# q's inverse RMS moved into the softmax scale, k's RMS on its own, and a new order of the mixing stage in a two-layer decoder

### What does this kernel compute?

```python
h = rmsnorm(x, mix_norm[l])
c_q, c_kv, k_pe, q_s, k_s, v_s = jnp.split(h @ w_in[l], split_idx, axis=-1)
# latent attention, 4 heads: 128 columns without and 64 with rotation
q_a = (rmsnorm(c_q, ...) @ mla_w_q_b[l]).reshape(B, S, 4, 192)
kv_a = (rmsnorm(c_kv, ...) @ mla_w_kv_b[l]).reshape(B, S, 4, 256)
k_nope, v_a = kv_a[..., :128], kv_a[..., 128:]
k_a = jnp.concatenate([k_nope, broadcast(k_pe)], axis=-1)
q_a = rmsnorm(q_a, mla_q_norm[l])        # per head, over 192
k_a = rmsnorm(k_a, mla_k_norm[l])
# the last 64 columns of q_a and k_a are rotated
out_a = dense_causal_attention(q_a, k_a, v_a, 192 ** -0.5)
# sliding window (SWA): 8 query heads, 2 key heads of 64, with a sink
q_b = apply_rope(rmsnorm(q_s, swa_q_norm[l]), cos, sin)
k_b = apply_rope(rmsnorm(k_s, swa_k_norm[l]), cos, sin)
out_b = sliding_window_sink_attention(q_b, k_b, v_b, swa_sinks[l], 64 ** -0.5)
mixed = jnp.concatenate([rmsnorm(out_a, ...), rmsnorm(out_b, ...)], axis=-1)
x = x + mixed @ w_o[l]
```

### What does the change do?

It makes q from the unscaled product and puts q's inverse RMS into the scale of the exponential and into the shift; the factor 1/192 or 1/64 of the mean is folded with the softmax scale, so that the constants for epsilon change. The window's gain vectors are multiplied into rotary tables, once per layer, on POOL. k's inverse RMS is computed apart and earlier. The squares of q's rotary part go from DVE to ACT. Block 1's projection is made bank by bank, the latent bank first. The five transposes of q and k are placed one by one, and each half of the output norm has its own inverse RMS and its own turn. The diff, cut to its core:

```diff
 GpSimd
-                for t in range(TB):
-                    latent(l, t)
-                    window(l, t)
-                    mla(l, t)
+                rope_tables(l)
+                ...
+                latent(l, 0)
+                window(l, 0)
+                latent(l, 1)
+                latent_keys(l, 0)
+                latent_queries(l, 0)
+                window(l, 1)
+                latent_keys(l, 1)
+                latent_queries(l, 1)
+            def latent_keys(l, t):
+                rs = rs_m[:, t, 4:8]
+                pool.wait_ge(kv_squares_done, l * TB + (t + 1))
+                step(pool.tensor_tensor(rs, ss_part[:, t, 4:8], ss_pe[:, t, :].to_broadcast([P, 4]), ALU.add))
+                rstd(rs, rs, consts[:, 1, 0:4], k_rstd)
 ScalarE
+            def kv_squares(l, t):
+                act.wait_ge(kv_done, l * TB + (t + 1))
+                for c in range(MH):
+                    sq = act.activation(work[:, 3, c * NOPE:(c + 1) * NOPE], A[t][:, 0, c * NOPE:(c + 1) * NOPE],
+                                        ACT.Square, scale=MLA_QK ** -0.5, accum_out=ss_part[:, t, MH + c:MH + c + 1])
+                sq.then_inc(kv_squares_done, 1)
+                if t == 1:
+                    act.activation(v_mla[:, t, :], A[t][:, 1, :], ACT.Copy).then_inc(v_copied, 1)
+            def q_nope_copy(l, t):
+                act.wait_ge(mla_done, l * TB + (t + 1))
+                act.activation(qkn[:, CQN:CQN + 4, :], heads(UV[t][:, 0, :], MH), ACT.Copy).then_inc(q_nope_copied, 1)
+            def q_squares(l, t):
+                for c in range(MH):
+                    act.activation(attn[:, c * NOPE:(c + 1) * NOPE], UV[t][:, 0, c * NOPE:(c + 1) * NOPE],
+                                   ACT.Square, accum_out=ss_part[:, t, c:c + 1])
+                act.wait_ge(q_rope_read, l * TB + (t + 1))
+                junk = qkn[:, CKR:CKR + 2, :].rearrange("p a b -> p (a b)")
+                for c in range(MH):
+                    sq = act.activation(junk[:, c * ROPE:(c + 1) * ROPE], UV[t][:, 1, c * ROPE:(c + 1) * ROPE],
+                                        ACT.Square, accum_out=ss_part[:, t, 8 + c:9 + c])
+                sq.then_inc(q_squares_done, 1)
@@ softmax
-                                          scale=MLA_SCALE if latent_heads else SWA_SCALE,
+                                          bias=shift[:, b % 2, j:j + 1], scale=query_rstd(t, b)[:, j:j + 1],
@@ the list of work, from block 0's latents to the first softmaxes
+                latent_squares(l, 0)
+                swa_copies(l, 0)
+                tail_copies(l, 0)
                 latent_high(l, 0)
-                mla_parts(l, 0)
+                latent_squares(l, 1)
+                kv_squares(l, 0)
+                q_nope_copy(l, 0)
+                latent_high(l, 1)
+                q_squares(l, 0)
                 ...
+                swa_copies(l, 1)
+                keep_q_nope(l, 0)
+                keep_k_nope(l, 0)
+                tail_copies(l, 1)
+                keep_swa_q(l, 0)
+                keep_swa_k(l, 0)
+                kv_squares(l, 1)
+                split(mix + 6, 0)
                 softmax(l, 0, 0)
+                q_nope_copy(l, 1)
+                probs_copy(l, 0, 0)
                 softmax(l, 0, 1)
-                probs_copy(l, 0, 0)
-                mla_parts(l, 1)
+                q_squares(l, 1)
                 probs_copy(l, 0, 1)
+                keep_q_nope(l, 1)
+                split(mix + 6, 1)
                 softmax(l, 0, 2)
 VectorE
+            def latent_keys(l, t):
+                dve.wait_ge(k_rstd, l * TB + (t + 1))
+                dve.tensor_tensor(qkn[:, CKN:CKN + 4, :], heads(A[t][:, 0, :], MH), spread(rs_m[:, t, 4:8], NOPE),
+                                  ALU.mult).then_inc(k_nope_ready, 1)
@@ the list of work
                 latent_norm(l, 0)
                 window_sums(l, 0)
+                window_queries(l, 0)
                 latent_lo(l, 0)
-                window_norm(l, 0)
-                mla_sums(l, 0)
-                mla_norm(l, 0)
+                window_keys(l, 0)
+                kpe_rotate(l, 0)
                 latent_norm(l, 1)
+                query_rope(l, 0)
+                value_copy(l, 0)
+                latent_lo(l, 1)
+                latent_keys(l, 0)
                 window_sums(l, 1)
+                keep_rope(l, 0)
+                window_queries(l, 1)
+                window_keys(l, 1)
+                kpe_rotate(l, 1)
                 maxima(l, 0, 0)
+                split(mix + 6, 0)
                 maxima(l, 0, 1)
+                query_rope(l, 1)
+                latent_keys(l, 1)
+                ...
 TensorE
-                input_main(l, 1, range(0, 2))
+                input_main(l, 1, range(0, 4), [0])
                 transpose_latent(l, 0)
-                input_main(l, 1, range(2, 4))
-                latent_products(l, 0)
-                input_main(l, 1, range(4, KD))
+                input_main(l, 1, range(4, KD), [0])
+                kv_products(l, 0)
+                q_nope_products(l, 0)
+                q_rope_products(l, 0)
+                input_main(l, 1, range(0, 5), [1])
+                transpose_latent(l, 1)
+                input_main(l, 1, range(5, KD), [1])
+                transpose_q_nope(l, 0)
+                transpose_k_nope(l, 0)
+                transpose_swa_q(l, 0)
+                transpose_rope(l, 0)
                 input_tail(l, 1)
-                transpose_qk(l, 0, 0, 5)
-                transpose_latent(l, 1)
+                transpose_swa_k(l, 0)
+                kv_products(l, 1)
                 scores(l, 0, 0)
+                q_nope_products(l, 1)
                 scores(l, 0, 1)
-                latent_products(l, 1)
+                q_rope_products(l, 1)
                 transpose_probs(l, 0, 0)
                 scores(l, 0, 2).then_inc(unit_freed, 2)
                 values(l, 0, 0)
+                transpose_q_nope(l, 1)
                 transpose_probs(l, 0, 1)
                 scores(l, 0, 3)
                 values(l, 0, 1)
+                transpose_k_nope(l, 1)
                 transpose_probs(l, 0, 2)
+                transpose_swa_q(l, 1)
                 values(l, 0, 2)
-                transpose_qk(l, 1, 0, 3)
+                transpose_rope(l, 1)
                 transpose_probs(l, 0, 3)
-                transpose_qk(l, 1, 3, 5)
+                transpose_swa_k(l, 1)
                 values(l, 0, 3)
+                transpose_norm(l, 2, 0, range(4))
                 scores(l, 1, 0)
                 scores(l, 1, 1)
+                output_chunk(l, 0, 0)
                 ...
+                    if b == 4:
+                        transpose_norm(l, 2, 1, range(4))
                     values(l, 1, b)
-                for k in range(4, KD - 1):
+                for k in range(6, KD):
                     output_chunk(l, 0, k)
-                transpose_norm(l, 2, 1)
-                output_chunk(l, 0, KD - 1)
-                for k in range(KD):
+                output_chunk(l, 1, 0)
+                transpose_norm(l, 2, 1, range(4, KD))
+                for k in range(1, KD):
                     output_chunk(l, 1, k)
```

More of the change, by code:

```diff
@@ L138, in hybrid_trunk @@
         rot = sb("rot", [P, 2 * 640])
-        rot_in, rot_tmp = rot[:, 0:640], rot[:, 640:1280]
+        rot_tmp = rot[:, 640:1280]
+        swa_q_cos, swa_q_sin, swa_k_cos, swa_k_sin = (heads(rot[:, j * P:(j + 1) * P], TB) for j in range(4))
         attn = sb("attn", [P, D])
-        kpe_g = attn[:, D - ROPE:D]
         kpe = heads(attn[:, 512:512 + TB * ROPE], TB)
+        kpe_sq = heads(attn[:, 640:640 + TB * ROPE], TB)
+        kpe_g, kpe_t, kpe_r = (attn[:, D - j * ROPE:D - (j - 1) * ROPE] for j in (3, 2, 1))
         xg = xn
@@ L238, in hybrid_trunk @@
         swa_used = sem("swa_used")
+        swa_k_ready = sem("swa_k_ready")
+        kv_done = sem("kv_done")
         mla_done = sem("mla_done")
[L240 to L246, removed]
+        kv_squares_done = sem("kv_squares_done")
+        q_squares_done = sem("q_squares_done")
+        k_rstd = sem("k_rstd")
+        q_rstd = sem("q_rstd")
+        v_copied = sem("v_copied")
+        q_nope_copied = sem("q_nope_copied")
+        q_rope_read = sem("q_rope_read")
+        q_rope_ready = sem("q_rope_ready")
+        k_nope_ready = sem("k_nope_ready")
+        k_rope_ready = sem("k_rope_ready")
+        q_nope_psum = sem("q_nope_psum")
+        k_nope_psum = sem("k_nope_psum")
+        swa_q_psum = sem("swa_q_psum")
+        rope_psum = sem("rope_psum")
+        swa_k_psum = sem("swa_k_psum")
+        q_nope_kept = sem("q_nope_kept")
+        k_nope_kept = sem("k_nope_kept")
+        swa_q_kept = sem("swa_q_kept")
+        rope_kept = sem("rope_kept")
+        swa_k_kept = sem("swa_k_kept")
+        swa_q_ready = sem("swa_q_ready")
+        tables_ready = sem("tables_ready")
         scores_done = sem("scores_done")
@@ L374, in norm_rstd @@
                 if k == 2:
```

(133 more changed lines are left out.)

267 lines of the change are left out of this document (135 added, 132 removed).

### Where does the old version spend its time?

One profiled execution on the slowest core, in us unless ns is written; L12 is line 12 of the kernel. 1 busy time (PEld: TensorE's weight loads), 2 busy tenths in 40 slices (PEclk: granted clock), 3 DMA queues, 4 the chain that ended last, 5 costly groups with the idle time before them and its releaser, 6 DMA issues. The chain is left out here.

```text
span 973.8 us, 14632 instructions
## 1 busy us (share of the span) xinstructions
PE 953.0 (98%) x5000; PEld 799.2 (82%) x5000; DVE 639.5 (66%) x941; ACT 527.7 (54%) x1018; POOL 58.9 (6%) x100
## 2 busy tenths in 40 slices
PE   7999999999899999999999999999989999999998
PEld 5888888888577888888878888888866778888887
DVE  5766666677766766666676666667774666666663
ACT  6655555564665555555555555555564655555552
POOL 3000000032111000000010000001320100000000
PEclk9999999999999999999999999999996999999999
DMA  8755555550054755555556555555301447555541
GB/s 300 240 194 193 186 185 189 193 195 2 22 168 157 251 187 190 193 194 187 179 163 227 187 193 194 186 187 183 114 1 44 156 146 240 194 194 186 184 168 44
DMA packets 45812, 165.41 MB, mean 170 GB/s; under 512 B 5296, under 2 KB 5296, under 8 KB 45776
## 3 DMA queue, kind: packets, MB, share of 16 engines
q1 hardware_dynamic: 44496, 160.98, 49.5%
q0 software_dynamic: 992, 3.42, 1.0%
q10 hardware_dynamic: 288, 0.54, 0.1%
HBM read 163.86 MB, written 1.05 MB: 169 GB/s over the span
## 5 line engine op out<-in xcount | busy, mean ns | idle before, releaser
L733 DVE TENSOR_TENSOR wlo<-raw,whi 128x1024 fp32r<-128x1024 f32 x304 | 370.5, 1224 | 132.5 <-ACT whi L433 132.2
L433 ACT ACTIVATE whi<-raw 128x1024 fp32r<-128x1024 f32 x304 | 316.7, 1051 | 9.4 <-DMA raw<-stream 9.4
L1148 PE MATMUL UV<-acts,whi 128*128 128x512 f32 x1280 | 318.9, 391 | 0.0
L1148 PEld LDWEIGHTS UV<-acts,whi 128*128 128x128 f32 x1280 | 234.9, 188 | 46.8 <-DVE wlo L733 1.4
L1155 PEld LDWEIGHTS UV<-acts,wlo 128*128 128x128 f32 x1280 | 174.3, 190 | 12.2
L1155 PE MATMUL UV<-acts,wlo 128*128 128x256 f32 x1280 | 178.8, 283 | 0.0
L1100 PE MATMUL A<-whi,ht_hi 128*128 128x512 f32 x352 | 138.2, 393 | 0.0
L1103 PE MATMUL A<-wlo,ht_hi 128*128 128x512 f32 x352 | 137.9, 392 | 0.0
L1104 PE MATMUL A<-whi,ht_lo 128*128 128x512 f32 x352 | 137.0, 389 | 0.0
L493 ACT ACTIVATE ht_hi<-work 128x256 fp32r<-128x256 f32 x80 | 33.4, 418 | 121.9 <-DVE work L808 121.9
L489 ACT ACTIVATE work<-UV 128x256 f32<-128x256 f32 x80 | 30.7, 383 | 88.6 <-PE UV L1155 88.6
(11 more groups left out here) (160 smaller groups left out, 857.7 us busy)
## 6 DMA issues: line engine op xcount, KB each, us to landing
raw<-stream SPq DMA_DIRECT2D x304, 512.0 KB, 3.3
gain<-norm_gains POOLq DMA_DIRECT2D x5, 512.0 KB, 4.4
out<-x SPq DMA_DIRECT2D x4, 256.0 KB, 2.0
sgain<-small_gains POOLq DMA_DIRECT2D x2, 324.0 KB, 4.7
x<-x_in SPq DMA_DIRECT2D x1, 512.0 KB, 3.3
x<-x_in ACTq DMA_DIRECT2D x1, 512.0 KB, 7.5
cs<-rope POOLq DMA_DIRECT2D x1, 128.0 KB, 5.5
cgain<-col_gains POOLq DMA_DIRECT2D x2, 1.0 KB, 5.1
```

The lines of the kernel that those rows point to most:

```text
L433: act.activation(whi_half(unit, half), raw[:, n % RAW, :], ACT.Copy).then_inc(hi_done, 1)
L733: dve.tensor_tensor(wlo_half(unit, half), raw[:, n % RAW, :], whi_half(unit, half).bitcast(F32), ALU.subtract).then_inc(split_done, 1)
L1148: last = pe.matmul(UV[c][:, j, :], whi_half(unit, j)[:, k * P:(k + 1) * P], acts[:, :, k, :], start=k == 0, stop=False, skip_group_check=True)
```

### How long did it take before?

| | us |
|---|---|
| median of 3 runs (lowest, highest) | 975.82 (971.32, 976.38) |
| the profiled execution's own time | 975.88 |
| its span in the profile | 973.8 |
| PE busy (share of the span) | 953.0 (98%) |
| DVE busy | 639.5 (66%) |
| ACT busy | 527.7 (54%) |
| POOL busy | 58.9 (6%) |
| mean granted TensorE clock | 0.989 |

### What was predicted before the run?

TensorE, working 98% of the span, was taken to bound the kernel, so only its waits could be regained: 5.1 + 0.8 + 1.3 - 1.8 = 5.4 us, from 975.8 to 970.4 us, range 965.5 to 976.5.

### What happened to the run time?

The kernel now needs 2.4% more time.

The changed kernel took 995.75 us (median of 4 runs, 991.55 to 1000.15) against 976.09 us before on the same chip, ratio 1.024 with a 95% interval of 1.0196 to 1.0283. The forecast was 970.4 us. The four executions differ by their clock: 991.55 and 992.27 us at a mean granted clock of 0.981, 999.22 us at 0.974 and 1000.15 us at 0.971. The profiled one is the slowest of them, so its trace shows 24.6 us of loss in the span where the medians differ by 19.7.

The account below looks back on a forecast made before the run.

Parts of the forecast that it names:

- The 5.1 us of waits before the q and k transposes: TensorE's waits over both layers before transposing q and k, 2.8 and 2.3 us, should go almost whole.
- the 0.8 us before the first scores: TensorE's wait before the first scores, 0.8 us over both layers, should go too.
- ACT gets a weight split, a copy and more squares before the softmaxes, 2 to 3 us: Per block before the softmaxes, ACT gets a q copy, four rotary squares and one weight split, estimated at 2 to 3 us.
- 1.8 us of new waits over both layers: Loss booked for new or longer TensorE waits for probabilities and the early half norm; about 2 us a layer called possible.
- The waits for values and for transposes of normalized rows: TensorE's waits before products with values and transposes of normalized rows should fall from 3.3 to 2 us, a 1.3 us gain.
- The way to the other side: First block's key chain behind second block's latent work; TensorE waits 4 us a layer more, ending near 979 us; slower: 0.12.

### Why was the prediction wrong?

**The main cause.** Waits of TensorE were not removed but moved and enlarged, and its clock fell in them. Two weight splits stand in the wrong place of the in-order lists: one too early, before the third softmax of row block 0, for which TensorE then stands 3.4 us in each layer, and one too late, behind the window attention's result, for which it stands 2.4 us. From within the first wait on, the granted clock is at 1.2 GHz for 24 us. With the first wait filled by products that nothing uses, and nothing else changed, the clock stayed at 2.4 GHz and the mixing stage fell from 118.4 and 118.6 to 108.8 us.

The sum, by the profiled executions: the mixing stages took 102.5 and 110.2 us before and 118.4 and 118.6 us after, 24.3 of the 24.6 us between the spans. At full clock the changed one takes 108.8 us and the one before 102.5, so the new order costs 2 x 6.3 = 12.6 us without the clock. The two splits make 8.3 us of it: with both moved and the short waits left filled a stage takes 104.7 us. The clock takes 9.6 + 9.8 = 19.4 us after. Before it took 7.7 us, in layer 1 alone, where the part from block 1's first scores to its last values took 32.99 us for 25.30 in layer 0; the difference is 11.7. The profiled execution had the lowest clock of the four, so in the median the clock's share is smaller: the medians differ by 19.7 us.

**The 5.1 us of waits before the q and k transposes and the 0.8 us before the first scores should go.** Right as far as it goes: these waits are absent from the list after. But the part of the stage that they stood in did not end sooner. With the early split moved away, block 1's scores still began 56.5 us after the first input product, against 56.3 us before, with only four more transposes done by then. Five waits of 0.25 to 1.2 us for softmaxes, kept keys and copied probabilities, 3.3 us together, took the place. The same stretch had held 3.25 us of waits before. The step that failed is the one from a vanished wait to a shorter stage: behind it lay a chain of scores, maximum, softmax, transposes and copy that was as long.

**ACT gets a weight split, a copy and more squares before the softmaxes, 2 to 3 us, and 1.8 us of new waits over both layers were booked for it.** This was the term that sank the sum. The split on ACT takes 1.06 us, but it was priced as work on an engine with slack. DVE, in order, stood for it 1.57 us and then worked 1.22 us while the scores were ready, and TensorE stood 3.4 us a layer. Not all of that comes back when it is moved, since four shorter waits stand behind it: at full clock the part from block 0's to block 1's scores falls from 22.74 to 20.91 us, 1.8 us a layer. The last unit's split costs 2.3 us a layer more (20.55 to 18.26 us from the last values to the second FFN). The booked 1.8 us for both layers stand against a new order that costs 12.6 us at full clock, with the removed waits already counted in its favour.

**The waits for values and for transposes of normalized rows were to fall from 3.3 to 2 us.** They rose to 6.7 us (3.6 and 3.1). The half-by-half norm did what it was made for: the 0.73 us a layer before the transposes of block 1's output norm are gone. But its pieces now stand in front of other work in two lists. On ACT the high part of the early half norm (L536) stands in front of a copy of transposed probabilities (L731) and waits for TensorE's transposes, and TensorE then stands 1.18 us before the values that need the copy:

```profile
293.09 0.60 ACT L536 ACTIVATE acts<-UV 128x512 fp32r<-128x512 f32 x1 [1.67 <-PE UV L1240]
293.59 0.59 ACT L731 ACTIVATE work<-UV 128x512 f32<-128x512 f32 x1
294.23 1.10 PE L1502 MATMUL UV<-v_swa,work 128*128 128x64 f32 x8 [1.18 <-ACT work L731]
```

On DVE the late half's low part stands in front of block 0's residual sum, and the wait before the second FFN's norm grew from 0.2 to 1.55 us. Both causes are read from the trace; neither was tried by moving the work. The exponentials also grew: one over 128 columns took 0.37 us with a constant scale and 0.46 us with a scale for each row, eight of them in block 0's two window softmaxes; what that cost was not measured.

**The clock was left out altogether.** The profile before had one of its 40 slices at a granted clock of 0.6, in layer 1's mixing stage, and the windows there show 0.50 from 735 to 745 us. The forecast costed every idle microsecond at its own length. In the kernel before the same waits sometimes bring the clock down and sometimes do not: both layers have 0.69, 1.15 and 1.41 us of them at the same place, and in the profiled execution the clock stayed at 1.00 in layer 0 and fell in layer 1. Of 26 executions of it on two chips the mean clock was 0.993 to 0.998 in 16 (968 to 972 us) and 0.988 or 0.989 in 10 (975.6 to 976.8 us), so its time has two values.

**The way to the other side** was named as block 0's key chain (squares, RMS, scaling, transposes) being late, ending near 979 us. That chain was in time; no wait for `qkn` is left. The loss began 13 us behind block 0's first scores, and it was larger than the path named.

Of the 2.15 us a layer that remain at full clock with both splits moved and the short waits filled (104.7 against 102.5), 1.9 lie behind block 1's first scores, and TensorE's waits there say where: 0.16 and 1.17 us before values and 1.56 us before the second FFN's norm, against 0.73 and 0.23 us, both before norms, in the kernel before. So it is the new places of the output norm's halves rather than the costlier softmax, as far as waits tell. What stays open: no run moved those halves. What makes a stretch at 1.2 GHz end within 10 us in one execution and last over 20 in another is not settled either; the same wait of 3.4 us was followed by 24 us in one layer and by 7 us in the other of one execution, with the last weight unit's split alone moved.

### What carries over to other kernels?

Price work put into an in-order list by what stands behind it: a weight split of 1.06 us on ScalarE and 1.22 us on VectorE, in front of the only chain that TensorE waits for, made a wait of 3.4 us, and the clock's fall in it cost 9.6 us more. An item that itself waits for something late is the worst to have in front: VectorE stood 3.63 us with a split behind a result, and 4.74 us with a residual sum behind a norm. When the waits of a stage are taken away, follow the next chain of that stage to the same point before booking the gain. And look up the granted clock of the stage: where it already falls in some executions, an idle microsecond of TensorE may cost more than itself. Short unused products in a wait that can't be removed brought back what the clock took here (118.4 to 108.8 us for the stage), and they held nothing back: with 27 of them a layer block 1's first scores came 56.6 us after the first input product, without them 56.5 us.

### What did the runs show of the hardware?

The clock does not need one long wait to fall. After five waits of 0.25 to 1.19 us within 7 us the granted clock went to 0.50 for 17 us. In the wait of 3.4 us it fell 1.3 us after TensorE had stopped in layer 0 and 1.9 us after in layer 1. The Trainium skill, TensorE: Matmul & The Clock Gate, section "A second HAM failure mode: psum-queue depth-cycling", describes for bf16 products of 512 columns a TensorE that idles shortly and often between groups of products, with a clock that swings between half and full; this trace agrees in that short waits were enough, here among small float32 products and transposes.

The clock stays down while PE is busy throughout: the stretches at 1.2 GHz lasted 7, 14, 17 and 24 us, with idle time of TensorE only in their first 9 us.

Products of constants in bf16 held the clock up: with 28 of them, 3.22 us, it was 1.00 where without them it was 0.50 for 24 us, and 27 spread over five waits held it at a mean of 0.998 in all four runs.

A scale read from a tile made an exponential over 128 columns 0.09 us longer (0.46 for 0.37 us). The Trainium skill, ScalarE: Activation LUTs, section "What ACT_TABLE_LOAD costs", gives about 93 ns for each operand of this kind; the two traces agree.
